# First expert pair's rows by one-hot matmuls, and experts chosen over 32 masked logits, in a two-block transformer kernel

## Chip, cores and metric

One core of a Trainium2 chip. The metric is device time in microseconds; the times of the kernel before are three runs.

## What is computed

The reference runs 512 tokens of width 1024 through a first block (forgetting attention, retention, memory cross-attention), then through a second block: a gated delta-net mixer, and a mixture of experts. The change lies in that last part:

```python
def hier_moe(h, router_group_w, router_expert_w, w_gate, w_up, w_down):
    group_logits = h @ router_group_w                      # [512, 4]
    group_idx = argmax(group_logits)
    group_prob = softmax(group_logits)[group_idx]
    exp_logits = (h @ router_expert_w).reshape(N, 4, 8)[group_idx]
    top_p, top_local = top_k(softmax(exp_logits), 2)
    gate = group_prob * top_p / sum(top_p)
    expert_id = group_idx * 8 + top_local                  # 2 of 32 experts per token
    ...                                                    # tokens sorted by expert
    y = (silu(x_e @ w_gate[e]) * (x_e @ w_up[e])) @ w_down[e]
    out[token] += gate * y
```

Here h is x after an RMS norm; the sum over experts is added to x, and a last RMS norm gives the output. Everything is float32.

## The kernel before, in words

The kernel is written by hand, with one instruction stream for each engine and semaphores between them; nothing is reordered by a compiler. The order on each engine is the order of its function (`block.sync`, `block.gpsimd`, `block.scalar`, `block.vector`, `block.tensor`).

*Router.* After the norm (x normalized is `xn` for token tiles 0 and 1, `xn_b` for 2 and 3; `xn_b` lies at the address `o_f`), TensorE makes 4 + 32 logits for each token (L533 to L535 in `router_logits`), turns them into columns (L2123) and raises `r_mm`. VectorE then chooses: `first_max` is five linked operations (maximum, is-equal, times weights, maximum, is-equal), and `tt` (L1622) and `red` (L1625) are the linked two-operand operation and reduction; "linked" means that the next instruction waits for a semaphore that this one raises. It finds the group (`goh`), selects that group's 8 logits into `sel` (four products and a reduction), searches `sel` twice, and expands the two results to one-hots `E0`, `E1` over 32 experts (eight products); `E` is their sum and raises `r_E` (L1661). TensorE sums `E` over all earlier tokens (L2188 to L2195), which gives each token its rank within each expert, in PB[1] (`r_rk`). VectorE works out from it (L1679 to L1701) the slot of each token and expert choice in a table, `di` (`r_dst`).

*Table and gather.* Each expert has 64 slots (CAP) of an HBM table of (token number, gate). POOL scatters 8 x 128 entries into it (L700), reloads the table twice into SBUF (`ix`, L704), VectorE makes from it `ix2` (tokens of each pair of experts), `ixf`, `hg` (half the gate of each slot) and the one-hot `G` that puts results back to tokens (L1745 to L1747, L1724, from `toks`, a row of token numbers that SyncE loads at L596). POOL then gathers, for each of 16 pairs of experts, 2 x 64 rows of normalized x from an HBM copy `scr_h` into `xs` (L711; empty slots are out of bounds and move nothing). The gathers of pairs 0 and 1 go out at once, that of pair p waits for the transposes of pair p - 2.

*Experts.* TensorE transposes a pair's rows (`transpose_next`, L2202, semaphore `x_tr`), ACT and VectorE copy halves of it to `xT` (L1091 `x_ca`, L1712 `x_cd`). Each expert has 6 weight panels of 1024 KB: four gate/up (L2211) and two down (L2225). VectorE's `hidden_mid` (L1719) multiplies the hidden values of an expert by `hg`, and TensorE transposes them (L2218) between gate/up panels 1 and 2 of the next expert, waiting for `h_mid`. `combine` (L2237) adds a pair's result to x by `G`. The pair's transposes for p + 1 come after the gate/up panels of the even expert e = 2p.

*Panel stream.* SyncE issues the 192 panels in order of use into 17 SBUF slots (`m_a`, `m_b`, `m_c`, `m_d`; slot 16 is `m_d`, also at `o_f`). The first 17 go out when their room is free; panel n >= 17 waits for `m_mm` >= n - 16, that is for TensorE to be done with panel n - 17:

```python
                if n == 16:
                    for par in range(2):
                        sp.wait_ge(hn_st[par], 16 * NT // 2)
                if n >= NSLOT:
                    sp.wait_ge(m_mm, n - NSLOT + 1)
                load_panel(e, j, n, m_full[n % NSLOT])
```

*End.* After the last expert, ACT squares and sums x for each tile (L1139) and takes the root (L1140), VectorE scales (L1800, L1801), SyncE stores (L620). A branch for experts with over 64 tokens stands before that on every engine.

Of the kernel before, what the change touches and what calls it, by code (L numbers as in the profile page):

```python
# [7 lines left out]
ALU = mybir.AluOpType  # L8
ACT = mybir.ActivationFunctionType
# [174 lines left out]
def program(nc, A, out):  # L184
# [69 lines left out]
    with ExitStack() as ctx:  # L254
# [106 lines left out]
        xT, _ = at("xT", [P, 2, KD, P], offset=o_hT + 8192)  # L361

        def m_slot(n):
            s = n % NSLOT
            if s < 14:
                return m_a[:, s, :] if s < 6 else m_b[:, s - 6, :]
            return m_c[:, s - 14, :] if s < 16 else m_d[:]
# [23 lines left out]
        hg, _ = at("hg", [P, NB], offset=o_tg + 64 + 4 * NB)  # L391
        assert o_tg + 64 + 8 * NB <= oi + 4 * KD * N_END

        fld, c0 = {}, 0
        for name, n in (("L", 36), ("gs", 4), ("ge", 4), ("gw", 4), ("goh", 4), ("t4", 32), ("sel", 8), ("w8", 8),
                        ("oh0", 8), ("oh1", 8), ("E0", 32), ("E1", 32), ("E", 32), ("tm", 32)):
            fld[name] = rb[:, c0:c0 + NT * n].rearrange("p (t n) -> p t n", t=NT)
            c0 += NT * n
# [8 lines left out]
        cx = col(NOV + 1)  # L407
        assert c0 <= 2048
        gates = tgb[:, :, 1]
        ba = gs[:, 0:32].rearrange("p (c n) -> p c n", c=4)  # L410
# [98 lines left out]
        x_g = [sem("x_g0"), sem("x_g1")]  # L509
        h_th, h_sl, h_mid, h_tr, h_cp, y_ev = [sem(n) for n in ("h_th", "h_sl", "h_mid", "h_tr", "h_cp", "y_ev")]  # L510
        y_lo, h_G, c_mm, c_add = [sem(n) for n in ("y_lo", "h_G", "c_mm", "c_add")]
        s_out = sem("s_out")
# [45 lines left out]
        def _(sp):  # L558
# [30 lines left out]
            for n, (e, j) in enumerate(PANELS):  # L589
                if n == 5:  # L590
                    sp.wait_ge(mm_done, o2_first + 8)
                if n == 6:
                    sp.wait_ge(mm_done, NSTEP)
                if n == 12:
                    sp.wait_ge(r_mm, 1)
                    sp.dma_start(toks[:], A["toks"].broadcast_to([P, S])).then_inc(s_tok, 16)  # L596
                if n == 16:
                    for par in range(2):
                        sp.wait_ge(hn_st[par], 16 * NT // 2)
                if n >= NSLOT:  # L600
                    sp.wait_ge(m_mm, n - NSLOT + 1)
                load_panel(e, j, n, m_full[n % NSLOT])
# [28 lines left out]
        def _(pool):  # L631
# [82 lines left out]

            for p in range(NPAIR):
                if p >= 2:
                    pool.wait_ge(x_tr, p - 1)
                gather(P, p % 2, ix2[:, p:p + 1], x_g[p % 2])
# [11 lines left out]
        def _(act):  # L730
# [358 lines left out]

            def x_copy_act(buf):  # L1090
                return act.activation(xT[:, buf, 0:4, :].rearrange("p a b -> p (a b)"), PB[0][:], ACT.Copy)  # L1091

# [8 lines left out]

            act.wait_ge(x_tr, 1)
            x_copy_act(0).then_inc(x_ca, 1)
            for e in range(NE + 1):
                if e:
                    act.wait_ge(h_tr, e)
                    mT_copy((e - 1) % 2).then_inc(h_cp, 1)
                if e < NE:
                    act.wait_ge(m_mm, PANEL_NO[e, 3] + 1)
                    if e >= 2:  # L1110
                        act.wait_ge(h_mid, e - 1)
                    tanh_half(e % 2).then_inc(h_th, 1)
                if e % 2 == 0 and e // 2 + 1 < NPAIR:
                    p = e // 2 + 1
                    act.wait_ge(x_tr, p + 1)
                    x_copy_act(p % 2).then_inc(x_ca, 1)
                if e:
                    act.wait_ge(m_mm, PANEL_NO[e - 1, 5] + 1)
                    if e >= 3:
                        act.wait_ge(c_mm, 4 * ((e - 1) // 2))  # L1120
                    y_copy((e - 1) % 2).then_inc(y_ev, 1)
            with act.register("act_nov") as r:
                act.reg_load(r, ov[0:1, NOV:NOV + 1])
                with act.If(act.snap(r) > 0):
                    with act.Fori(0, NOV) as b:
# [19 lines left out]
        def _(dve):  # L1145
# [481 lines left out]
            def wide(a, n):  # L1627
                return a.unsqueeze(2).broadcast_to([P, NT, n])

            def first_max(values, n, mx_, w, oh, weights):  # L1630

# [11 lines left out]

            ge = F["t4"].rearrange("p t (g e) -> p t g e", g=NG)
            for g in range(NG):
                tt(ge[:, :, g, :], F["L"][:, :, NG + EPG * g:NG + EPG * (g + 1)],
                   F["goh"][:, :, g:g + 1].broadcast_to([P, NT, EPG]), ALU.mult)
            red(F["sel"], F["t4"].rearrange("p t (g e) -> p t e g", g=NG), ALU.add)
            w8 = rowc[:, R_W8:R_W8 + EPG]
            first_max(F["sel"], EPG, m0, F["w8"], F["oh0"], w8)  # L1650
            link(dve.scalar_tensor_tensor(F["sel"], F["oh0"], NEG, F["sel"], ALU.mult, ALU.add))
            first_max(F["sel"], EPG, m1, F["w8"], F["oh1"], w8)
            dve.wait_ge(r_e, 1)
            dve.tensor_tensor(de, m1, m0, ALU.subtract).then_inc(r_g, 1)

            for i in range(2):
                Ei = F[f"E{i}"]
                for g in range(NG):
                    tt(Ei[:, :, EPG * g:EPG * (g + 1)], F[f"oh{i}"],
                       F["goh"][:, :, g:g + 1].broadcast_to([P, NT, EPG]), ALU.mult)  # L1660
            dve.tensor_tensor(F["E"], F["E0"], F["E1"], ALU.add).then_inc(r_E, 1)  # L1661

# [9 lines left out]
            tt(gates[:, 4:8], gates[:, 0:4], de, ALU.mult)  # L1672
            for i in range(2):

                tt(F["tm"], F[f"E{i}"], rowc[:, R_I32:R_I32 + NE].unsqueeze(1).broadcast_to([P, NT, NE]), ALU.mult)
                red(ek[:, 4 * i:4 * i + 4], F["tm"], ALU.add)

            dve.wait_ge(r_rk, 1)
            link(dve.tensor_copy(cnt, PB[1][:, NT * NE:(NT + 1) * NE]))  # L1679
            link(dve.tensor_scalar(ovc, cnt, -1.0 - HALF, 1.0 / CAP, ALU.add, ALU.mult))  # L1680
# [3 lines left out]
            tt(ove, ovi, ovc, ALU.subtract)  # L1684
            for i in range(2):
                Ei, sl = F[f"E{i}"], slice(4 * i, 4 * i + 4)
                tt(F["tm"], Ei, PB[1][:, 0:NT * NE].rearrange("p (t n) -> p t n", t=NT), ALU.mult)
                red(rk[:, sl], F["tm"], ALU.add)
                tt(F["tm"], Ei, ove.unsqueeze(1).broadcast_to([P, NT, NE]), ALU.mult)
                red(ovk[:, sl], F["tm"], ALU.add)  # L1690
            link(dve.tensor_scalar(qk_, rk, -HALF, 1.0 / CAP, ALU.add, ALU.mult))
# [9 lines left out]
            dve.tensor_copy(di[:], tq).then_inc(r_dst, 1)  # L1701

            c7 = cmp7.rearrange("p (j e) -> p j e", j=NOV)
            tt(c7, ovi.unsqueeze(1).broadcast_to([P, NOV, NE]),
# [5 lines left out]

            def x_copy_dve(buf):
                return dve.tensor_copy(xT[:, buf, 4:8, :].rearrange("p a b -> p (a b)"), PB[1][:])  # L1712

# [36 lines left out]
            slot_rows(1, 1)  # L1750
            dve.wait_ge(x_tr, 1)
            x_copy_dve(0).then_inc(x_cd, 1)
            for e in range(NE + 1):
# [16 lines left out]
                hidden_mid(e % 2, e).then_inc(h_mid, 1)  # L1770
                if e % 2 == 0 and e // 2 + 1 < NPAIR:
                    p = e // 2 + 1
                    dve.wait_ge(x_tr, p + 1)
                    x_copy_dve(p % 2).then_inc(x_cd, 1)
# [34 lines left out]
        def _(pe):  # L1809
# [449 lines left out]
            def transpose_next(p):  # L2259
                pe.wait_ge(x_g[p % 2], 16 * (p // 2 + 1))  # L2260
                if p:
                    pe.wait_ge(x_ca, p)
                    pe.wait_ge(x_cd, p)
                if p >= 3:
                    pe.wait_ge(c_add, 8 * (p - 2))
                pair_transpose(p % 2).then_inc(x_tr, 1)

            pe.wait_ge(r_dst, 1)
            transpose_next(0)
            for e in range(NE + 1):  # L2270
# [6 lines left out]
                for j in range(4):  # L2277
# [9 lines left out]
                    if e % 2 and e >= 3:  # L2287
                        pair_combine((e - 3) // 2, j)
                if e % 2 == 0 and e // 2 + 1 < NPAIR:
                    transpose_next(e // 2 + 1)  # L2290
                if e:
# [10 lines left out]
            with pe.register("pe_nov") as r:  # L2302
                pe.reg_load(r, ov[0:1, NOV:NOV + 1])
                with pe.If(pe.snap(r) > 0):
                    with pe.Fori(0, NOV) as b:
                        pe.wait_ge(x_g[0], b * 16 + (8 * NPAIR + 16))
                        pe.wait_ge(c_add, b * 8 + 8 * NPAIR)
# [90 lines left out]
```

## Time and profile before

| what | value |
|---|---|
| median of 3 runs (lowest, highest) | 1966.63 us (1966.19, 1968.82) |
| the profiled execution | 1973.07 us |
| its span, first to last instruction | 1971.1 us |
| mean granted TensorE clock | 0.959 |
| PE, DVE, ACT, POOL busy | 91%, 48%, 31%, 4% |
| bytes moved, mean | 326.17 MB, 165 GB/s |
| expert panels, each | 1024.0 KB |

Busy shares are means over the whole span. A row of the trace gives the start in us from the span's start, the duration, the line of the kernel, the operation, output <- input tiles and shapes; a float32 matmul is two records. PE is TensorE's matmul, PEld its weight load, DVE is VectorE, ACT ScalarE, POOL GpSimd, SP SyncE. In the chain of waits "DMA" is a transfer that was waited for.

### The profile page before, as it was taken

The numbers are of one execution on the slowest core, as the hardware profiler recorded it, in microseconds if no ns is written. First come the engines' busy times: TensorE is split into PE (matmuls) and PEld (weight loads), VectorE is DVE, ScalarE is ACT, GpSimd is POOL, SyncE is SP. The second block draws the span as 40 slices with busy tenths as digits, with TensorE's granted clock in tenths as the row PEclk, the third lists the DMA queues.
The fourth block names the chain that finished last, engine by engine and source line by source line (L and its number), as shares of the span: only waits on it lengthen the run. The fifth ranks groups of instructions, "written<-read, shape, count | busy, mean of one in ns | idle before, by whom it ended". The sixth has DMA issues, their size and how long they took to land.

```text
span 1971.1 us, 23226 instructions
## 1 busy us (share of the span) xinstructions
PE 1799.6 (91%) x9382; PEld 1274.0 (65%) x9382; DVE 939.3 (48%) x1564; ACT 606.6 (31%) x1073; POOL 79.8 (4%) x90
## 2 busy tenths in 40 slices
PE   5999999999988999999995889988957999999996
PEld 4978888888867877777763668778842333333332
DVE  4344555455564554544555565654661333333334
ACT  5433233333333323333244554423320111111102
POOL 0000000000000000000000000052011000000000
PEclk8999999999988999999996989989978999999999
DMA  5612222122312112222221122300276999999995
GB/s 197 214 65 86 86 75 97 69 92 97 118 43 96 65 65 97 75 95 77 75 78 40 43 86 86 107 1 12 118 304 256 420 420 420 420 420 420 420 421 242
DMA packets 50894, 326.17 MB, mean 165 GB/s; under 512 B 8224, under 2 KB 8272, under 8 KB 14176
## 3 DMA queue, kind: packets, MB, share of 16 engines
q1 hardware_dynamic: 44320, 305.65, 39.4%
q0 software_dynamic: 6320, 17.95, 2.7%
q8 instruction: 76, 1.25, 0.2%
q10 hardware_dynamic: 144, 1.05, 0.1%
q14 instruction: 34, 0.28, 0.0%
HBM read 323.50 MB, written 5.31 MB: 167 GB/s over the span
## 4 chain that ended last, share of the span: by engine, by line
PE 72%; DMA 11%; DVE 8%; ACT 5%; issue 3%; POOL 1%; SPq 0%; DVEq 0%; ACTq 0%; POOLq 0%
PE PJ L533 15%; PE PJ L535 15%; PE PJ L534 15%; PE PJ L2211 7%; DMA m_b<-in_w_moe 4%; DMA m_a<-in_w_moe 4%; PE PJ L2225 3%; PE PB L2237 2%; PE PB L1973 2%; DMA m_c<-in_w_moe 1%; PE PB L2038 1%; PE PB L1934 1%; PE PB L1966 1%; PE PB L2052 1%; DVE x L1357 1%
## 5 line engine op out<-in xcount | busy, mean ns | idle before, releaser
L533 PE MATMUL PJ<-hT_hi,w_hi 128*128 128x512 f32 x832 | 343.8, 413 | 7.5 <-DVE x L1357 6.1
L535 PE MATMUL PJ<-hT_hi,w_lo 128*128 128x512 f32 x832 | 327.0, 393 | 0.0
L1158 DVE TENSOR_TENSOR w_lo<-w_raw,w_hi 128x1024 fp32r<-128x1024 f32 (+1 forms) x224 | 228.2, 1031 | 207.3 <-ACT w_hi L752 207.0
L534 PE MATMUL PJ<-hT_lo,w_hi 128*128 128x512 f32 x832 | 326.8, 393 | 0.0
L752 ACT ACTIVATE w_hi<-w_raw 128x1024 fp32r<-128x1024 f32 (+1 forms) x224 | 196.1, 899 | 14.9 <-PE PJ L535 13.6
L533 PEld LDWEIGHTS PJ<-hT_hi,w_hi 128*128 128x128 f32 x832 | 158.1, 190 | 48.3 <-issue 16.1
L534 PEld LDWEIGHTS PJ<-hT_lo,w_hi 128*128 128x128 f32 x832 | 158.2, 190 | 36.8 <-issue 6.1
L535 PEld LDWEIGHTS PJ<-hT_hi,w_lo 128*128 128x128 f32 x832 | 157.6, 189 | 34.6
L808 ACT ACTIVATE sc<-sc,stats 128x256 f32<-128x256 f32 (+2 forms) x80 | 43.4, 542 | 326.1 <-DVE stats L1238 326.1
L1737 DVE TENSOR_TENSOR x<-x,PB 128x512 f32<-128x512 f32 x128 | 82.0, 683 | 113.0 <-PE PB L2237 112.9
L533 PE MATMUL PJ<-w_hi,oT_hi 128*128 128x512 f32 x256 | 109.6, 428 | 8.7 <-DVE oT_lo L1282 8.7
L2211 PE MATMUL PJ<-m_b,xT 128*64 128x512 f32 x472 | 111.2, 599 | 3.6 <-DMA m_b<-in_w_moe 3.6
L533 PE MATMUL PJ<-w_hi,hT_hi 128*128 128x256 f32 x384 | 110.2, 287 | 3.0 <-DVE rt L1316 3.0
L1357 DVE TENSOR_TENSOR x<-x,PJ 128x1024 f32<-128x1024 f32 x80 | 97.2, 1215 | 31.4 <-PE PJ L535 31.1
L535 PE MATMUL PJ<-w_hi,hT_lo 128*128 128x256 f32 x384 | 108.6, 283 | 0.0
L534 PE MATMUL PJ<-w_lo,hT_hi 128*128 128x256 f32 x384 | 108.6, 283 | 0.0
L535 PE MATMUL PJ<-w_hi,oT_lo 128*128 128x512 f32 x256 | 102.8, 401 | 0.0
L534 PE MATMUL PJ<-w_lo,oT_hi 128*128 128x512 f32 x256 | 102.7, 401 | 0.0
L2211 PE MATMUL PJ<-m_a,xT 128*64 128x512 f32 x376 | 90.1, 608 | 4.8 <-DMA m_a<-in_w_moe 4.0
L533 PEld LDWEIGHTS PJ<-w_hi,hT_hi 128*128 128x128 f32 x384 | 73.5, 191 | 7.7 <-DVE rt L1316 3.8
L534 PEld LDWEIGHTS PJ<-w_lo,hT_hi 128*128 128x128 f32 x384 | 73.6, 192 | 0.3
L535 PEld LDWEIGHTS PJ<-w_hi,hT_lo 128*128 128x128 f32 x384 | 73.5, 192 | 0.0
(386 smaller groups left out, 2712.5 us busy)
## 6 DMA issues: line engine op xcount, KB each, us to landing
w_raw<-in_w_all SPq DMA_DIRECT2D x92, 1024.0 KB, 4.8
m_b<-in_w_moe SPq DMA_DIRECT2D x88, 1024.0 KB, 26.9
m_a<-in_w_moe SPq DMA_DIRECT2D x71, 1024.0 KB, 26.6
m_c<-in_w_moe SPq DMA_DIRECT2D x22, 1024.0 KB, 27.1
m_d<-in_w_moe SPq DMA_DIRECT2D x11, 1024.0 KB
aux<-scr_c POOLq DMA_DIRECT2D x6, 512.0 KB, 4.6
aux<-in_decay POOLq DMA_DIRECT2D x6, 512.0 KB, 4.3
gbc<-in_gains POOLq DMA_DIRECT2D x4, 512.0 KB, 6.7
```

The lines of the kernel that those rows point to most:

```text
L533: pe.matmul(dst, lh, rh, start=start, stop=False)
L534: pe.matmul(dst, lh, rl, start=False, stop=False)
L535: return pe.matmul(dst, ll, rh, start=False, stop=stop)
L752: act.activation(w_hi[:, n % SPLIT, j * w:(j + 1) * w], w_raw[:, n % RAW, j * w:(j + 1) * w], ACT.Copy).then_inc(hi_done, 1)
L808: act.activation(sc[:, k % 2, 0:un["w"]], sc[:, k % 2, 0:un["w"]], ACT.Exp, bias=mx[:, k % 2:k % 2 + 1], accum_out=rsum[:, k % 2:k % 2 + 1 ...
L1158: dve.tensor_tensor(w_lo[:, n % SPLIT, j * w:(j + 1) * w], w_raw[:, n % RAW, j * w:(j + 1) * w], w_hi[:, n % SPLIT, j * w:(j + 1) * w].bit ...
L1357: dve.tensor_tensor(x[:, c, :], x[:, c, :], pj[:], ALU.add).then_inc(freed_dve, 1)
L1737: dve.tensor_tensor(xc, xc, banks[c][:], ALU.add).then_inc(c_add, 1)
L1973: last = pe.matmul(PO[:, i * P:(i + 1) * P], lhs, pT[:, k % 2, a * P:(a + 1) * P], start=(a == 0), stop=(a == w // P - 1))
L2211: last = pe.matmul(PJ[0][c * CAP:(c + 1) * CAP, S * i:S * i + S], xT[:, buf, k, half * CAP:(half + 1) * CAP], w[:, kk * D + c * S:kk * D + ...
L2225: last = pe.matmul(PJ[1][c * CAP:(c + 1) * CAP, S * i:S * i + S], mT[:, i, kk * P + j * CAP:kk * P + (j + 1) * CAP], w[:, kk * D + c * S:k ...
L2237: last = pe.matmul(banks[c][:], G[rows, i, t * P:(t + 1) * P], y[rows, i, :], start=(m == 0), stop=(m == len(parts) - 1))
```

## The change

- For the first pair of experts, VectorE makes one-hots of the ranks (`OH`, eight operations of 128x64: token t's rank in expert i, times E), and TensorE multiplies `xn` by them: 8 x 4 products of 128x128x128 into PB[2] and PB[3], which gives the transposed rows directly. The gather and the transposes of pair 0 go away. All other pairs still use the table.
- SyncE waits for these products (`x_tr` >= 1) ahead of panel 16, since slot 16 lies on `xn_b`.
- Pair 1's transposes and copies move from after expert 0's gate/up panels to after expert 1's.
- The search for the two experts runs over all 32 logits with those of other groups pushed down by 1e30.
- VectorE's order: `E` first, then the difference for the gates; products and reductions for both choices are merged; the one-hots wait for `toks` and stand ahead of the slot arithmetic; the copy of the first pair stands behind `di`.
- ACT runs one Sqrt ahead of the last norm.

```diff
 def next_pair(e):
+    if e == 1:
+        return 1
+    return e // 2 + 1 if e >= 2 and e % 2 == 0 and e // 2 + 1 < NPAIR else 0
...
+OH, _ = at("OH", [P, NT, P], offset=o_hT + 8192 + 4 * KD * P)
+E01 = rb[:, o_E:o_E + 8 * NE].rearrange("p (i t n) -> p i t n", i=2, t=NT)
+tm2 = rb[:, o_E + 12 * NE:o_E + 20 * NE].rearrange("p (i t n) -> p i t n", i=2, t=NT)
...
 if n == 16:                                     # SyncE, panels
+    sp.wait_ge(x_tr, 1)
     for par in range(2):
         sp.wait_ge(hn_st[par], 16 * NT // 2)
...
-for p in range(NPAIR):                          # POOL, gathers
-    if p >= 2:
+for p in range(1, NPAIR):
+    if p >= 3:
         pool.wait_ge(x_tr, p - 1)
     gather(P, p % 2, ix2[:, p:p + 1], x_g[p % 2])
...
-x_copy_act(0).then_inc(x_ca, 1)                 # ACT
+x_copy_act(0, PB[2]).then_inc(x_ca, 1)
...
+link(act.activation(sd[:, 0:1], epst, ACT.Sqrt))
 for t in range(NT):
     act.wait_ge(c_add, 8 * (NPAIR - 1) + 2 * t + 2)
...
+dve.wait_ge(n_lo, 2 * tiles_before[7])          # VectorE
+link(dve.tensor_scalar(w32[:], rowc[:, R_I32:R_I32 + NE], -1.0, float(NE), ALU.mult, ALU.add))
...
-for g in range(NG):
-    tt(ge[:, :, g, :], F["L"][:, :, NG + EPG * g:NG + EPG * (g + 1)],
-       F["goh"][:, :, g:g + 1].broadcast_to([P, NT, EPG]), ALU.mult)
-red(F["sel"], F["t4"].rearrange("p t (g e) -> p t e g", g=NG), ALU.add)
-first_max(F["sel"], EPG, m0, F["w8"], F["oh0"], w8)
-link(dve.scalar_tensor_tensor(F["sel"], F["oh0"], NEG, F["sel"], ALU.mult, ALU.add))
-first_max(F["sel"], EPG, m1, F["w8"], F["oh1"], w8)
+link(dve.tensor_scalar(F["goh"], F["goh"], -1.0, -NEG, ALU.add, ALU.mult))
+tt(Lm.rearrange("p t (g e) -> p t g e", g=NG),
+   F["L"][:, :, NG:NG + NE].rearrange("p t (g e) -> p t g e", g=NG),
+   F["goh"].unsqueeze(3).broadcast_to([P, NT, NG, EPG]), ALU.add)
+first_max(Lm, NE, m0, F["w32"], F["E0"], w32[:])
+link(dve.scalar_tensor_tensor(Lm, F["E0"], NEG, Lm, ALU.mult, ALU.add))
+first_max(Lm, NE, m1, F["w32"], F["E1"], w32[:])
+dve.tensor_tensor(F["E"], F["E0"], F["E1"], ALU.add).then_inc(r_E, 1)
 dve.wait_ge(r_e, 1)
 dve.tensor_tensor(de, m1, m0, ALU.subtract).then_inc(r_g, 1)
-for i in range(2):
-    Ei = F[f"E{i}"]
-    for g in range(NG):
-        tt(Ei[:, :, EPG * g:EPG * (g + 1)], F[f"oh{i}"],
-           F["goh"][:, :, g:g + 1].broadcast_to([P, NT, EPG]), ALU.mult)
-dve.tensor_tensor(F["E"], F["E0"], F["E1"], ALU.add).then_inc(r_E, 1)
...
+def per_token(o, row):
+    tt(tm2, E01, row, ALU.mult)
+    red(o.rearrange("p (i t) -> p i t", i=2), tm2, ALU.add)
...
 dve.wait_ge(r_rk, 1)
+link(dve.tensor_copy(F["r01"], rank[:, :, 0:2]))
+dve.wait_ge(s_tok, 16)
+for t in range(NT):
+    for i in range(2):
+        dve.tensor_scalar(OH[:, t, i * CAP:(i + 1) * CAP], toks[:, 0:CAP], F["r01"][:, t, i:i + 1],
+                          F["E"][:, t, i:i + 1], ALU.is_equal, ALU.mult).then_inc(r_oh, 1)
 link(dve.tensor_copy(cnt, PB[1][:, NT * NE:(NT + 1) * NE]))
...
-for i in range(2):
-    Ei, sl = F[f"E{i}"], slice(4 * i, 4 * i + 4)
-    tt(F["tm"], Ei, PB[1][:, 0:NT * NE].rearrange("p (t n) -> p t n", t=NT), ALU.mult)
-    red(rk[:, sl], F["tm"], ALU.add)
-    tt(F["tm"], Ei, ove.unsqueeze(1).broadcast_to([P, NT, NE]), ALU.mult)
-    red(ovk[:, sl], F["tm"], ALU.add)
+per_token(rk, rank.unsqueeze(1).broadcast_to([P, 2, NT, NE]))
+per_token(ovk, all_tokens(ove))
...
 dve.tensor_copy(di[:], tq).then_inc(r_dst, 1)
+dve.wait_ge(x_tr, 1)
+x_copy_dve(0, PB[3]).then_inc(x_cd, 1)
...
-pe.wait_ge(r_dst, 1)                            # TensorE
-transpose_next(0)
+for t in range(NT):
+    pe.wait_ge(n_xn, tiles_before[6] + t + 1)
+pe.wait_ge(r_oh, 2 * NT)
+for k in range(KD):
+    for t in range(NT):
+        last = pe.matmul(PB[2 + k // 4][:, (k % 4) * P:(k % 4 + 1) * P],
+                         xn_t(6, t)[:, k * P:(k + 1) * P], OH[:, t, :], start=(t == 0), stop=(t == NT - 1))
+last.then_inc(x_tr, 1)
 for e in range(NE + 1):
...
-    if e % 2 == 0 and e // 2 + 1 < NPAIR:
-        transpose_next(e // 2 + 1)
+    if next_pair(e):
+        transpose_next(next_pair(e))
```

## Rows read from the trace of the kernel before

**Rows 1.** Stretches: length, busy PE, PEld, DVE, ACT, POOL; clock, DMA share, GB/s.

```profile
1456.00:1459.00 3.00, 0.00 (x0) 0.00 (x0) 2.59 (x14) 0.60 (x2) 0.00 (x0) 1.00 1.03 425
1460.00:1472.00 12.00, 2.77 (x12) 2.63 (x12) 10.34 (x50) 0.20 (x1) 0.00 (x0) 0.50 1.02 425
1476.00:1498.00 22.00, 5.68 (x20) 2.94 (x22) 2.29 (x7) 0.60 (x1) 9.27 (x11) 0.52 0.16 40
1498.00:1499.00 1.00, 1.00 (x8) 0.36 (x6) 0.00 (x0) 0.00 (x0) 0.00 (x0) 1.00 0.68 98
1500.00:1720.00 220.00, 220.00 (x1106) 81.32 (x1104) 71.96 (x128) 26.98 (x57) 8.93 (x9) 1.00 1.01 420
1720.00:1930.00 210.00, 199.40 (x978) 70.19 (x976) 66.77 (x118) 22.68 (x48) 3.97 (x4) 1.00 1.01 420
```

**Rows 2.** SyncE's instructions in order of time: start, us, line, operation.

```profile
1455.41 0.33 SPq L596 DMA_DIRECT2D toks<-in_toks  x1
...
1458.62 0.33 SPq L584 DMA_DIRECT2D m_d<-in_w_moe  x1
1497.68 2.04 SPq L584 DMA_DIRECT2D m_a<-in_w_moe  x2
```

**Rows 3.** The chain of waits around the hole: start, us, what.

```profile
1481.56 2.10 DMA scr_tab<-tg,di
...
1487.77 3.59 DMA xs<-scr_h,ix
...
1491.49 1.96 PE PB L2202 x8
...
1494.27 8.53 PE PJ L2211 x32
1502.80 1.03 PE PB L2202 x8
...
1507.78 3.58 PE PJ L2211 x16
```

**Rows 4.** VectorE in order of time, router to expert 0.

```profile
1456.80 0.17 DVE L1642 TENSOR_TENSOR rb<-rb 128x16 f32<-128x16 f32 x1
...
1462.53 0.29 DVE L1661 TENSOR_TENSOR rb<-rb 128x128 f32<-128x128 f32 x1
...
1465.75 0.19 DVE L1679 COPY rb<-PB 128x32 f32<-128x32 f32 x1
...
1467.11 0.29 DVE L1622 TENSOR_TENSOR rb<-rb,PB 128x128 f32<-128x128 f32 x1
...
1471.51 0.17 DVE L1701 CAST di<-rb 128x8 int32<-128x8 f32 x1
...
1487.44 0.88 DVE L1724 TENSOR_SCALAR G<-toks,ixf 128x512 fp32r<-128x512 f32 x2
...
1503.71 0.48 DVE L1719 SCALAR_TENSOR_TENSOR mid<-msl,hg,PJ 128x256 f32<-128x256 f32 x1
```

**Rows 5.** The tile toks: its readers (ns), and its load.

```profile
L1724 DVE TENSOR_SCALAR G<-toks,ixf x32: 477/480/486, 1487.4 to 1945.6; 128x512 fp32r<-128x512 f32 x32
...
DMA to landing us min/median/max: 9.7/9.7/9.7
```

**Rows 6.** The chain of waits in the delta-net's solve.

```profile
1351.08 3.57 PE PB L2038 x32
```

**Rows 7.** The tile xs: its 16 gathers, issue to landing.

```profile
DMA to landing us min/median/max: 3.4/8.1/8.6
```

**Rows 8.** POOL's DMA queue: 1472 to 1484 us, then 1504 to 1514 us.

```profile
q0 software_dynamic: 256, 0.01, 1.7%
...
q0 software_dynamic: 144, 0.23, 6.0%
```

**Rows 9.** ACT's table load and VectorE's first reciprocal in the last norm.

```profile
1957.42 1.28 ACT L1140 ACT_TABLE_LOAD   x1
...
1962.36 0.16 DVE L1800 RECIPROCAL stats<-stats 128x1 f32<-128x1 f32 x1 [2.36 <-ACT stats L1140]
```

More of the change, by code:

```diff
@@ L361, in program, with next_pair @@
         xT, _ = at("xT", [P, 2, KD, P], offset=o_hT + 8192)
+        def next_pair(e):
+            if e == 1:
+                return 1
+            return e // 2 + 1 if e >= 2 and e % 2 == 0 and e // 2 + 1 < NPAIR else 0
         def m_slot(n):
@@ L391, in program @@
         hg, _ = at("hg", [P, NB], offset=o_tg + 64 + 4 * NB)
-        assert o_tg + 64 + 8 * NB <= oi + 4 * KD * N_END
+        w32, _ = at("w32", [P, NE], offset=o_tg + 64 + 8 * NB)
+        assert o_tg + 64 + 8 * NB + 4 * NE <= oi + 4 * KD * N_END
+        OH, _ = at("OH", [P, NT, P], offset=o_hT + 8192 + 4 * KD * P)
         fld, c0 = {}, 0
-        for name, n in (("L", 36), ("gs", 4), ("ge", 4), ("gw", 4), ("goh", 4), ("t4", 32), ("sel", 8), ("w8", 8),
-                        ("oh0", 8), ("oh1", 8), ("E0", 32), ("E1", 32), ("E", 32), ("tm", 32)):
+        for name, n in (("L", 36), ("gs", 4), ("ge", 4), ("gw", 4), ("goh", 4), ("Lm", 32),
+                        ("w32", 32), ("E0", 32), ("E1", 32), ("E", 32), ("tm", 32), ("tm1", 32), ("r01", 2)):
+            if name == "E0":
+                o_E = c0
             fld[name] = rb[:, c0:c0 + NT * n].rearrange("p (t n) -> p t n", t=NT)
@@ L510, in program @@
         h_th, h_sl, h_mid, h_tr, h_cp, y_ev = [sem(n) for n in ("h_th", "h_sl", "h_mid", "h_tr", "h_cp", "y_ev")]
+        r_oh = sem("r_oh")
         y_lo, h_G, c_mm, c_add = [sem(n) for n in ("y_lo", "h_G", "c_mm", "c_add")]
@@ L1088, in _, with x_copy_act @@
             act.activation(de, de, ACT.Exp).then_inc(r_e, 1)
-            def x_copy_act(buf):
-                return act.activation(xT[:, buf, 0:4, :].rearrange("p a b -> p (a b)"), PB[0][:], ACT.Copy)
+            def x_copy_act(buf, bank=PB[0]):
+                return act.activation(xT[:, buf, 0:4, :].rearrange("p a b -> p (a b)"), bank[:], ACT.Copy)
             def tanh_half(i):
@@ L1112, in _ @@
                     tanh_half(e % 2).then_inc(h_th, 1)
-                if e % 2 == 0 and e // 2 + 1 < NPAIR:
-                    p = e // 2 + 1
+                p = next_pair(e)
+                if p:
                     act.wait_ge(x_tr, p + 1)
@@ L1642, in _ @@
             dve.tensor_tensor(F["gs"], Lg, wide(gmx, NG), ALU.subtract).then_inc(r_g, 1)
-            ge = F["t4"].rearrange("p t (g e) -> p t g e", g=NG)
-            for g in range(NG):
-                tt(ge[:, :, g, :], F["L"][:, :, NG + EPG * g:NG + EPG * (g + 1)],
-                   F["goh"][:, :, g:g + 1].broadcast_to([P, NT, EPG]), ALU.mult)
-            red(F["sel"], F["t4"].rearrange("p t (g e) -> p t e g", g=NG), ALU.add)
-            w8 = rowc[:, R_W8:R_W8 + EPG]
-            first_max(F["sel"], EPG, m0, F["w8"], F["oh0"], w8)
-            link(dve.scalar_tensor_tensor(F["sel"], F["oh0"], NEG, F["sel"], ALU.mult, ALU.add))
-            first_max(F["sel"], EPG, m1, F["w8"], F["oh1"], w8)
+            link(dve.tensor_scalar(F["goh"], F["goh"], -1.0, -NEG, ALU.add, ALU.mult))
+            Lm = F["Lm"]
+            tt(Lm.rearrange("p t (g e) -> p t g e", g=NG),
[5 more added lines that the diff above has]
+            dve.tensor_tensor(F["E"], F["E0"], F["E1"], ALU.add).then_inc(r_E, 1)
             dve.wait_ge(r_e, 1)
             dve.tensor_tensor(de, m1, m0, ALU.subtract).then_inc(r_g, 1)
-            for i in range(2):
-                Ei = F[f"E{i}"]
-                for g in range(NG):
-                    tt(Ei[:, :, EPG * g:EPG * (g + 1)], F[f"oh{i}"],
-                       F["goh"][:, :, g:g + 1].broadcast_to([P, NT, EPG]), ALU.mult)
-            dve.tensor_tensor(F["E"], F["E0"], F["E1"], ALU.add).then_inc(r_E, 1)
             red(gsum, F["ge"], ALU.add)
@@ L1672, in _, with all_tokens @@
             tt(gates[:, 4:8], gates[:, 0:4], de, ALU.mult)
-            for i in range(2):
-                tt(F["tm"], F[f"E{i}"], rowc[:, R_I32:R_I32 + NE].unsqueeze(1).broadcast_to([P, NT, NE]), ALU.mult)
-                red(ek[:, 4 * i:4 * i + 4], F["tm"], ALU.add)
-            dve.wait_ge(r_rk, 1)
+            def per_token(o, row):
+                tt(tm2, E01, row, ALU.mult)
+                red(o.rearrange("p (i t) -> p i t", i=2), tm2, ALU.add)
+            def all_tokens(row):
+                return row.unsqueeze(1).unsqueeze(1).broadcast_to([P, 2, NT, NE])
+            per_token(ek, all_tokens(rowc[:, R_I32:R_I32 + NE]))
+            dve.wait_ge(r_rk, 1)
+            rank = PB[1][:, 0:NT * NE].rearrange("p (t n) -> p t n", t=NT)
+            link(dve.tensor_copy(F["r01"], rank[:, :, 0:2]))
[4 more added lines that the diff above has]
+                                      F["E"][:, t, i:i + 1], ALU.is_equal, ALU.mult).then_inc(r_oh, 1)
             link(dve.tensor_copy(cnt, PB[1][:, NT * NE:(NT + 1) * NE]))
@@ L1684, in _ @@
             tt(ove, ovi, ovc, ALU.subtract)
-            for i in range(2):
-                Ei, sl = F[f"E{i}"], slice(4 * i, 4 * i + 4)
-                tt(F["tm"], Ei, PB[1][:, 0:NT * NE].rearrange("p (t n) -> p t n", t=NT), ALU.mult)
-                red(rk[:, sl], F["tm"], ALU.add)
-                tt(F["tm"], Ei, ove.unsqueeze(1).broadcast_to([P, NT, NE]), ALU.mult)
-                red(ovk[:, sl], F["tm"], ALU.add)
+            per_token(rk, rank.unsqueeze(1).broadcast_to([P, 2, NT, NE]))
+            per_token(ovk, all_tokens(ove))
             link(dve.tensor_scalar(qk_, rk, -HALF, 1.0 / CAP, ALU.add, ALU.mult))
@@ L1701, in _, with x_copy_dve @@
             dve.tensor_copy(di[:], tq).then_inc(r_dst, 1)
+            def x_copy_dve(buf, bank=PB[1]):
+                return dve.tensor_copy(xT[:, buf, 4:8, :].rearrange("p a b -> p (a b)"), bank[:])
+            dve.wait_ge(x_tr, 1)
+            x_copy_dve(0, PB[3]).then_inc(x_cd, 1)
             c7 = cmp7.rearrange("p (j e) -> p j e", j=NOV)
@@ L1709, in _ @@
             dve.tensor_copy(ov[:], cx).then_inc(r_ov, 1)
-            def x_copy_dve(buf):
-                return dve.tensor_copy(xT[:, buf, 4:8, :].rearrange("p a b -> p (a b)"), PB[1][:])
             def hidden_silu(i):
@@ L1750, in _ @@
             slot_rows(1, 1)
-            dve.wait_ge(x_tr, 1)
-            x_copy_dve(0).then_inc(x_cd, 1)
             for e in range(NE + 1):
@@ L1770, in _ @@
                 hidden_mid(e % 2, e).then_inc(h_mid, 1)
-                if e % 2 == 0 and e // 2 + 1 < NPAIR:
-                    p = e // 2 + 1
+                p = next_pair(e)
+                if p:
                     dve.wait_ge(x_tr, p + 1)
@@ L2259, in transpose_next @@
             def transpose_next(p):
[L2260 to L2263, printed above, removed]
+                pe.wait_ge(x_g[p % 2], 16 * ((p + 1) // 2))
+                pe.wait_ge(x_ca, p)
+                pe.wait_ge(x_cd, p)
                 if p >= 3:
@@ L2288, in _ @@
                         pair_combine((e - 3) // 2, j)
-                if e % 2 == 0 and e // 2 + 1 < NPAIR:
-                    transpose_next(e // 2 + 1)
+                if next_pair(e):
+                    transpose_next(next_pair(e))
                 if e:
@@ L2305, in _ @@
                     with pe.Fori(0, NOV) as b:
-                        pe.wait_ge(x_g[0], b * 16 + (8 * NPAIR + 16))
+                        pe.wait_ge(x_g[0], b * 16 + 8 * NPAIR)
                         pe.wait_ge(c_add, b * 8 + 8 * NPAIR)
```

## The prediction

> **What bounds the kernel now.** I read the stretches first. From 1500 us to 1930 us the DMA share is 1.01 at 420 GB/s, and TensorE is idle for 210 - 199.40 = 10.6 us of the last 210 [rows 1]. The expert panels are the bound of everything behind 1500 us: 192 panels of 1024 KB, 2.50 us each at 420 GB/s; with the gathers' bytes between them I use 2.55 us. The same view shows a hole: between 1476 and 1498 us the DMA share is 0.16. SyncE's queue says why [rows 2]. Panel 16, the last that finds a free slot, is issued at 1458.62, and the next at 1497.68, when the first panel has been multiplied and slot 0 is free. So the panel stream stops when 17 panels are in, and what ends the hole is the first gate/up panel. The chain of waits [rows 3] tells what that panel waits for: eight scatters (the last issued at 1481.56 and landed at 1483.66), the reload of the table, the gather (3.59 us), the transposes (1.96 us), a copy, and then L2211. The kernel's end is the data start of any panel k behind the hole plus (192 - k) x 2.55 us, plus a tail. Data begin some 1.0 us after an issue (my estimate: issued at 1497.68, and the stretch 1498 to 1499 moves 98 GB/s [rows 1, 2]). Before: 1498.7 + 175 x 2.55 = 1944.9 us for the last panel.
>
> **The change, part by part.**
>
> *Choice of experts over 32 masked logits.* From the end of the group stage (1456.97) to the end of E (1462.82) lie 5.85 us [rows 4]: four products, a reduction, two searches over 8 columns, eight products for E0 and E1. In their place come one 128x16 operation (0.17, and 0.20 with its link [rows 4]), eleven 128x128 ones for the mask and the two searches, one more for the masked update, all at the cadence 0.32 that the linked 128x128 rows have (1467.11 shows 0.29 busy), and E: 0.20 + 12 x 0.32 + 0.30 = 4.3 us. E is ready 1.5 us earlier, at 1461.3. The new w32 row is computed while VectorE waits for the router's transposes: nothing. The moved subtraction and the gate work (nine small operations of 0.17 and their links, 1.8 us) now come after E together with the merged product and reduction (256 elements: 0.16 + 0.27 = 0.43 each by the slope from 4 to 128 columns, four times over the kernel against eight of 0.29). They end near 1464.0, and the rank sums, which take 1465.75 - 1462.82 = 2.9 us [rows 4], are ready at 1464.2: hidden.
>
> *toks.* VectorE now waits for it before the one-hots. It is issued at 1455.41 and lands 9.7 us later [rows 2, 5]: 1465.1. One copy of the ranks (0.2) ends at 1464.4, so 0.7 us of the gain is lost here. Queued behind this wait is all slot arithmetic, and thus the scatters.
>
> *Eight one-hots, 128x64.* No row of this size. Bounds: 0.06 us (an eighth of the 128x512 row of 0.48) to 0.23 us each; the nearest row is the 128x32 copy of 0.19 [rows 4, 5]. They are not linked, so their ends overlap; I take 0.17 each, 1.4 us, bounds 0.5 to 1.8. PE may start at 1466.6.
>
> *One-hot matmuls.* 8 x 4 float products 128x128x128, each two records. The Neumann steps at L2038 do the same form at full clock: 32 records in 3.57 us [rows 6], so 64 are 7.1 us. But TensorE's clock is at 0.50 of full here [rows 1]. The nearest restart is the one before: eight transposes took 1.96 us against 1.03 later, and the first 32 records of L2211 took 8.53 us against 2 x 3.58 (16 at 1507.78) [rows 3], so the restart cost 0.9 + 1.4 = 2.3 us. I take 7.1 + 2.3 = 9.4 us; bounds 7.1 (full clock) and 14.3 (half clock throughout). x_tr rises at 1476.0. The Trainium skill, TensorE: Matmul & The Clock Gate, Part 4: PE-mode transpose, says that transposes do not count as busy the way matmuls do; by that only the 1.4 us would be lost, and the sum would gain 0.9 us.
>
> *SyncE's new wait.* Panel 16 moves from 1458.62 to behind x_tr. That takes one panel (2.5 us) out of the prefetch, but it lands in the stream without waiting for a multiplied panel: issue at 1476.05 instead of panel 17's 1497.68, 21.6 us earlier. Nothing else is queued behind it on SyncE. Slot 0 comes free at 1476.0 + 0.83 + 1.8 = 1478.7, just as panel 16's data end near 1479.6, so no bubble.
>
> *The table.* It still feeds pair 1 and up, and it feeds hg, the gate that expert 0's mid needs. VectorE's slot work starts at 1466.5, is 0.6 us cheaper, and ends near 1471.7, as before (1471.51 + 0.17) [rows 4]. POOL's work keeps its time. Before, the trip ended with G at 1488.3 and in a quiet DMA system. Now panels flow from 1477.1. A gather lands in 3.4 us when quiet and 8.1 when not [rows 7], 4.7 us for 144 packets; a scatter is 256 / 8 = 32 packets [rows 8], so 1.05 us on the last scatter and 2.1 on the two table loads: 3.1 us. hg and G end at 1491.4, expert 0's mid at 1492.4 (before 1504.19 [rows 4]).
>
> *What is late next.* PE does experts 0 and half of 1 by 1476.85 + 7.16 + 3.58 = 1487.6 and then waits 4.8 us for mid. It has freed six slots, so SyncE has seven panels to stream (16 to 22): until 1477.1 + 7 x 2.5 = 1494.7, plus 0.6 us for each of two gathers (0.23 MB of rows [rows 8]) that before ran in the hole, 1495.9. The seventh slot comes free at 1492.4 + 0.5 + 1.8 to 3.6 = 1495.6; its data start at 1496.6. Lost: 1.2 + 0.7 us. PE is then 11.5 us ahead of before (expert 1 and pair 1's transposes done near 1499.8, against 1507.78 + 3.58) and has 10.6 us of idle time to give: 22 us, more than is asked. The DMA stays the bound.
>
> *Tail.* ACT's table for Sqrt (1.28 us at 1957.42) is loaded early. But the load ends at 1958.70, and VectorE's first reciprocal starts only at 1962.36 [rows 9], in a stretch with its branch. Taken as nothing; bounds 0 and 1.3. The gather of pair 0 that goes away was in the hole.
>
> **Sum.** 21.6 - 2.5 (panel 16) - 1.9 - 0.2 (spacing of the next slots) = 17.0 us. Crosscheck: 1496.6 + 169 x 2.55 = 1927.6 against 1944.9: 17.3. The profiled execution took 1973.07 us and becomes 1956.1. It stands 6.4 us above the median of the runs (1966.63), so for the median I say 1949.6.
>
> **Rivals.**
> *A, the table starves.* If each of the five scatters that meet the stream pays what a gather pays (4.7 us in turn), they last until the stream runs dry near 1495, mid ends at 1503.5, panel 23's data start at 1507.7, and the last panel ends at 1507.7 + 431 = 1938.7: 6.2 us gained, 1960.4 in the median. For it: the rows of the gather. Against: 32 packets instead of 144, and POOL's own pace of 1.3 us for each scatter. The Trainium skill, DMA: Bandwidth & Descriptors, Queues, rings and completion order, speaks against the change here: each DMA engine goes round its queues packet by packet, so a small transfer waits behind 8 KB ones; the trace agrees for the gather, and nothing in it yet shows the scatters under load.
> *B, the clock stays low through the one-hot matmuls,* or PE's 11.5 us and not the DMA set the end. 4.9 us later: about 12 us gained, 1954.6. For it: with PE idle the clock was 1.00 from 1456 to 1459 and 0.50 from 1460 on, through the rank sums [rows 1], and PE idles again before the one-hots.
> *C, slower.* The trip of A without relief: five scatters pay 4.7 in turn after the stream has run dry too (23.5 us), mid at 1514.9, data of panel 23 at 1519.1, end 1950.1: 5.2 us slower, 1971.8. It decides once mid ends after 1509.7 (panel 23's data at 1513.9 give the old end). Against: a dry stream competes with nothing.
> *D, nothing changes:* if the hole were hidden by something that I do not see behind it. The share of 1.01 throughout speaks against it. 1966.6.
> *E, better:* nothing lost to the table or gathers and the tail's 1.3 us: 19.1 + 1.3 = 20.4 us, 1946.2.
>
> **Chances.** Forecast 0.69, A 0.09, B 0.14, C 0.025, D 0.025, E 0.03. About 0.2% (3.9 us) is what a measurement of this kernel can tell from no change. Faster 0.95, same 0.025, slower 0.025. The range goes from E with a little scatter, 1945.5, over B to 1958.0, which takes in the bounds of clock, one-hots and toks, and leaves out A, C and D.
>
> **What would show it.** Right: E ready near 1461.3; one-hot matmuls from 1466.6 to 1476.0, the clock rising inside them; SyncE's panel 16 there and panel 17 near 1478.7; the hole of 1476 to 1498 cut to about 4 us, with a dent near 1496; PE waiting on hidden mid at 1487 to 1492; DMA share 1.01 after that and the last panel's wait 17 us earlier. Wrong: one-hot matmuls over 12 us; scatters landing late and a second hole behind panel 22; PE without idle time behind 1720 us; an end that does not follow the panel stream.

## The result and the profile after

| | before | changed |
|---|---|---|
| median of 6 runs each | 1968.61 us | 1960.05 us |
| lowest, highest | 1966.19, 1970.45 | 1958.57, 1962.73 |
| profiled execution, its span | 1973.07, 1971.1 | 1960.07, 1958.2 |
| ratio of the times | | 0.9952, 95% interval 0.9942 to 0.9963 |

The kernel became 8.6 us faster by the medians. I had said 17.0 us (1949.6), and 1960.05 lies above my range too.

The two profiled spans differ by 12.9 us, but not all of that is the change's. VectorE's copy of the router's logits, the first instruction behind code that the change did not touch, starts at other times in the two profiles. The row of the kernel before (VectorE in order of time is the view, start and duration first), then that of the changed one:

```profile
1455.42 0.31 DVE L1639 COPY rb<-PB 128x144 f32<-128x144 f32 x1 [4.17 <-PE PB L2123]
```

```profile
1452.70 0.31 DVE L1657 COPY rb<-PB 128x144 f32<-128x144 f32 x1 [4.06 <-PE PB L2144]
...
1458.26 0.29 DVE L1670 TENSOR_TENSOR rb<-rb 128x128 f32<-128x128 f32 x1
...
1462.49 1.87 DVE L1700 TENSOR_SCALAR OH<-toks,rb 128x64 f32<-128x64 f32 x8 [0.85 <-DMA toks<-in_toks]
...
1469.28 0.17 DVE L1720 CAST di<-rb 128x8 int32<-128x8 f32 x1
...
1494.82 0.48 DVE L1742 SCALAR_TENSOR_TENSOR mid<-msl,hg,PJ 128x256 f32<-128x256 f32 x1
```

So 2.7 us of the difference lie ahead of the change; the changed kernel's second profile, below, shows that this stretch varies by itself. From here on I count from that copy, "the copy" for short. From the copy to the end of the span it is 1971.1 - 1455.42 = 515.7 us before and 1958.2 - 1452.70 = 505.5 us changed: the change is worth 10.2 us in the profiles, which agrees with the 8.6 of the medians given their scatter.

SyncE's instructions in the changed kernel, against [rows 2]:

```profile
1473.26 0.33 SPq L597 DMA_DIRECT2D m_d<-in_w_moe  x1
1476.03 8.91 SPq L597 DMA_DIRECT2D m_a<-in_w_moe  x6
1499.70 14.99 SPq L597 DMA_DIRECT2D m_b<-in_w_moe  x8
```

Panel 16 goes out 20.6 us behind the copy, panel 17 at 23.3; before, panel 17 went out at 42.3. The hole's end did move as planned. But after panel 22 (the sixth of the m_a group) nothing goes out for 14.8 us, until 1499.70. The stretches show the second hole (columns as in [rows 1]):

```profile
1480.00:1482.00 2.00, 2.00 (x12) 0.86 (x10) 0.00 (x0) 0.38 (x1) 0.45 (x1) 1.00 0.94 214
1494.00:1495.00 1.00, 0.00 (x0) 0.00 (x0) 0.96 (x4) 0.00 (x0) 1.00 (x1) 0.50 0.27 107
1499.00:1500.00 1.00, 1.00 (x4) 0.23 (x2) 0.00 (x0) 0.00 (x0) 0.00 (x0) 0.50 0.00 0
1501.00:1502.00 1.00, 1.00 (x6) 0.23 (x2) 0.00 (x0) 0.00 (x0) 0.00 (x0) 0.77 0.74 254
...
1720.00:1930.00 210.00, 202.23 (x998) 71.81 (x994) 68.82 (x122) 22.90 (x49) 3.99 (x4) 1.00 1.01 420
```

The panel stream runs dry at 1494 and is back only after 1501. The last row shows what bounds the end: TensorE is still idle for 7.8 us of the 210 behind 1720, and the DMA share is 1.01. The chain of waits says who held panel 6, whose slot panel 23 needs:

```profile
1479.48 6.49 DMA scr_tab<-tg,di
...
1486.84 5.87 DMA ix<-scr_tab
...
1495.36 0.69 PE PB L2239 x2
1496.05 6.28 PE PJ L2232 x16
```

The last scatter lands 6.49 us after its issue, against 2.10 in [rows 3], and the table's reload takes 5.87 us. Expert 0's hidden values then wait for the gates, TensorE for them, and the first 16 records of L2232 (panels 6 and 7) take 6.28 us, against 3.58 us at full clock: the granted clock is 0.50 until 1501 and rises in the stretch behind it.

### The profile page after: what moved, and what is told of

Read it like the earlier page. It is cut to its first block, busy times and chain, and to the rows that moved or that the text cites. A ratio compares the mean times of both kernels' runs of the same rounds, so it can differ in the third digit from the quotient of the medians.

```text
span 1958.2 us, 23333 instructions
## 1 busy us (share of the span) xinstructions
PE 1802.5 (92%) x9438; PEld 1279.5 (65%) x9438; DVE 939.5 (48%) x1557; ACT 606.5 (31%) x1074; POOL 79.1 (4%) x89
## 3 DMA queue, kind: packets, MB, share of 16 engines
q10 hardware_dynamic: 144, 1.05, 0.1%
## 4 chain that ended last, share of the span: by engine, by line
PE 73%; DMA 9%; DVE 9%; ACT 5%; issue 4%; POOL 1%; SPq 0%; DVEq 0%; ACTq 0%; POOLq 0%
PE PJ L546 15%; PE PJ L548 14%; PE PJ L547 14%; PE PJ L2232 8%; PE PJ L2246 4%; DMA m_b<-in_w_moe 3%; DMA m_a<-in_w_moe 3%; PE PB L2258 3%; PE PB L1994 2%; DMA m_c<-in_w_moe 1%; PE PB L2059 1%; PE PB L1955 1%; PE PB L1987 1%; PE PB L2073 1%; DVE x L1372 1%
## 5 line engine op out<-in xcount | busy, mean ns | idle before, releaser
L2232 PE MATMUL PJ<-m_b,xT 128*64 128x512 f32 x472 | 113.6, 612 | 2.8 <-DMA m_b<-in_w_moe 2.8
L2232 PE MATMUL PJ<-m_a,xT 128*64 128x512 f32 x376 | 88.1, 599 | 3.0 <-DMA m_a<-in_w_moe 2.0
L2232 PEld LDWEIGHTS PJ<-m_b,xT 128*64 128x64 f32 x472 | 31.8, 139 | 65.1 <-issue 59.6
```

Of the source, the lines that this page charges most:

```text
L2232: last = pe.matmul(PJ[0][c * CAP:(c + 1) * CAP, S * i:S * i + S], xT[:, buf, k, half * CAP:(half + 1) * CAP], w[:, kk * D + c * S:kk * D + ...
```

## The experiments

All medians of a group are against the kernel before on the same chip (1970.68 in the first group of four, 1969.81 in the second). They scatter by more than the effects here, so the profile of each is read from the copy to the end:

| run | span | copy at | copy to end | median, ratio's 95% interval |
|---|---|---|---|---|
| before | 1971.1 | 1455.42 | 515.7 | |
| changed | 1958.2 | 1452.70 | 505.5 | 1960.05, 0.9942 to 0.9963 |
| changed, again | 1954.9 | 1449.13 | 505.8 | 1960.29, 0.9941 to 0.9969 |
| choice only | 1962.5 | 1449.12 | 513.4 | 1968.74, 0.9976 to 1.0002 |
| busy wait | 1953.2 | 1449.12 | 504.1 | 1958.52, 0.9926 to 0.9965 |
| held panels | 1960.9 | 1451.44 | 509.5 | 1965.05, 0.9958 to 0.9982 |
| iota | 1953.9 | 1449.31 | 504.6 | 1960.46, 0.9934 to 0.9968 |
| gates by products | 1956.4 | 1452.81 | 503.6 | 1959.31, 0.9929 to 0.9957 |
| gates and pair 1's indices | 1954.0 | 1453.26 | 500.7 | 1956.21, 0.9918 to 0.9948 |
| without the Sqrt | 1958.6 | 1452.71 | 505.9 | 1961.35, 0.9947 to 0.9973 |

**The changed kernel again.** No edit.

> The changed kernel again, to see how much one profile differs from the next. By the profiles so far the stretch ahead of the router (up to VectorE's copy of the logits) varies by 6 us between executions of the same code, and the rest does not: from that copy to the end of the span 515.7 us before and 505.5 us changed. Expected: 505.5 within 0.5 us, and a median 8 to 10 us under the kernel before.

505.8 us from the copy, while the copy itself started 3.6 us earlier than in the first profile. The one visible difference inside is TensorE's clock: the one-hot products took 10.3 us here (1461.08 to 1471.36) and 8.7 in the first profile, and it cost the end 0.3 us only. Differences of 0.3 us between profiles mean nothing below; that size comes from this one pair, so it is a rough one.

**The choice of experts alone.** The one-hots, their products and the moved waits are taken out of the changed kernel:

```diff
...
-pe.wait_ge(r_oh, 2 * NT)
-for k in range(KD):
-    for t in range(NT):
-        last = pe.matmul(PB[2 + k // 4][...], xn_t(6, t)[...], OH[:, t, :], ...)
-last.then_inc(x_tr, 1)
+pe.wait_ge(r_dst, 1)
+transpose_next(0)
...
```

> Only the choice over 32 logits, VectorE's new order and merged products, and the early Sqrt; pair 0 by table, gather and transposes as before. The table's trip is on the chain that ends the hole in the panel stream, so what VectorE saves counts in full: 1.5 us up to E and 0.6 us in the slot arithmetic, 2.1 us faster than the kernel before. The rival, that the slot arithmetic was hidden behind something, gives 0.

2.3 us from the copy to the end, where 2.1 was expected. The median's gain is 1.9 us with an interval that contains 1, so the medians alone don't show it. By the profiles the operations of VectorE on the way to the scatters count in full, and of the change's 10.2 us some 8 belong to the one-hot products.

**TensorE kept busy while it waits.**

```diff
 if j == 2 and e:
+    if e == 1:
+        for _ in range(40):
+            pe.matmul(PB[0][:, 0:P], ident, ident, start=True, stop=True)
     pe.wait_ge(h_mid, e)
```

> The changed kernel, with 40 idle products of the identity (80 records, some 8.9 us) on TensorE while it waits for expert 0's hidden values. Theory 1 (the second hole is ended by panel 6's release, and TensorE's half clock makes that late): the 16 records of expert 1's second half take 3.6 us in place of 6.28, panel 23 is issued 1.8 us earlier, and the end comes 1.8 to 2.7 us earlier than in the changed kernel. Theory 2 (the end follows TensorE's start or something else behind the hole): 0, within 1 us.

The chain of waits, and then SyncE's queue:

```profile
1492.50 3.58 PE PJ L2232 x16
```

```profile
1494.41 14.04 SPq L597 DMA_DIRECT2D m_b<-in_w_moe  x8
```

The 16 records are back at 3.58 us. Panel 23 goes out 45.3 us behind the copy in place of 47.0, and the end comes 1.4 us earlier: a little under the expected 1.8, far from theory 2's 0. So the half clock costs about 1.4 us, and what frees panel 6 earlier moves the end nearly one for one.

**Panels held until the table is in.**

```diff
 if n == 16:
+    sp.wait_ge(r_ix, 32)
     sp.wait_ge(x_tr, 1)
```

> The changed kernel, but panel 16 and all behind it wait until the table is back in SBUF. Theory 1 (the scatters and the table's reload land late because panels flow): the last scatter lands 2.1 us after its issue in place of 6.5, the reload 2.0 in place of 5.9, expert 0's mid ends 8.2 us earlier. The stream then restarts 11 to 12 us later with 176 panels and no second hole: last panel at 1484 + 1 + 176 x 2.55 = 1934, 2 us slower than the changed kernel. Rival (the landings are late for a reason of their own, such as the earlier start): landings stay near 6 us and the time grows by 8 us or more.

The chain of waits in that run:

```profile
1478.53 2.20 DMA scr_tab<-tg,di
...
1481.61 2.05 DMA ix<-scr_tab
...
1484.85 8.42 DMA xs<-scr_h,ix
```

With no panels under way the last scatter lands in 2.20 us and the reload in 2.05, as before the change. Expert 0's hidden values are ready 34.8 us behind the copy (1485.77 + 0.48) in place of 42.6, 7.8 us earlier. The slow landings are the panel stream's doing. The end is 4.0 us later than in the changed kernel; I expected 2. SyncE's queue, and the GB/s of this run in slices of 1.75 us from 1460 to 1530, show most of the reason:

```profile
1483.67 0.33 SPq L597 DMA_DIRECT2D m_d<-in_w_moe  x1
```

```profile
GB/s 406 435 426 407 440 89 1 1 1 1 11 1 14 14 225 426 414 421 419 417 440 421 417 417 419 417 431 412 426 435 407 421 403 421 426 412 431 421 421 421
```

Panel 16 went out 32.2 us behind the copy, 0.9 us later than the expected 1484 (31.3 us). The changed kernel's panel 23 went out at 47.0, which by 2.55 us for each panel is worth a panel 16 at 29.15: 3.1 us of the 4.0. The gather of pair 1, 8.42 us and now itself under the stream, also made TensorE wait. But the stream moved 403 GB/s or more in every slice behind its restart, so nothing shows that this wait cost the end anything. The last 0.9 us stay open.

**Token numbers from an iota.**

```diff
+pool.iota(ti64[:], [[1, CAP]], base=0, channel_multiplier=0).then_inc(r_set, 1)
...
+link(dve.tensor_copy(tf64[:], ti64[:]))
...
-dve.wait_ge(s_tok, 16)
...
-dve.tensor_scalar(OH[...], toks[:, 0:CAP], ...)
+dve.tensor_scalar(OH[...], tf64[:], ...)
```

> The changed kernel with the 64 token numbers of the one-hots made by POOL's iota before the router, so that VectorE does not wait for the load of toks. The wait of 0.85 us goes, one-hots, slot arithmetic, scatters and the one-hot products all start 0.85 us earlier: 0.8 to 0.9 us faster than the changed kernel by theory 1 and 2; 0 if something else stands just behind toks.

0.9 us earlier than the first profile of the changed kernel, as expected, and 1.2 earlier than the second. The wait for `toks` was on the path.

**Gates and tokens of pair 0 from products.** VectorE makes each token's weight for experts 0 and 1, and TensorE picks them by slot with 16 small products behind expert 0's gate/up panels; pair 1's transposes stand behind expert 0's down panels.

```diff
+for i in range(2):
+    for c in range(2):
+        for t in range(NT):
+            last = pe.matmul(PB[0][c * CAP:(c + 1) * CAP, 2 * i:2 * i + 2],
+                             OH[:, t, i * CAP:(i + 1) * CAP], R0[:, t, i:i + 2], ...)
+last.then_inc(r_h0, 1)
...
-if next_pair(e):
+if next_pair(e) and e != 1:
     transpose_next(next_pair(e))
...
+if e == 1:
+    transpose_next(1)
```

> The changed kernel, with the gates and token numbers of pair 0's slots from 16 more small products of the one-hots (so experts 0 and 1 no longer wait for the table), and pair 1's transposes behind expert 0's down panels. Theory 1 (the table's trip and the gather under the panel stream are late): TensorE frees ten panels in place of six before it waits, but then it waits for pair 1's gather, which is issued 41 us after the logits' copy and lands some 8 us later; panel 27's data start at 57 us, and the end is 1 to 2 us earlier than in the changed kernel (503.5 to 504.5 us from the copy). Rival (only expert 0's wait for its gates matters): the second hole goes and 6 to 7 us are gained.

503.6 us: 1.9 us earlier than changed, within the expectation, and nothing like the 6 to 7 us of the rival. The wait had moved on. TensorE's row:

```profile
1502.49 1.97 PE L2251 MATMUL PB<-cst,xs 128*128 128x128 f32 x8 [7.51 <-DMA xs<-scr_h,ix]
```

**The same, with pair 1's indices from products too.** One-hots of experts 2 and 3 (eight more operations of VectorE behind `di`), four products that give pair 1's token numbers by slot, and the gather of pair 1 ahead of the table's reload, together with the iota.

```diff
+for t in range(NT):
+    last = pe.matmul(PB[0][:, 4:6], OH2[:, t, :], R0[:, t, 0:2], start=(t == 0), stop=(t == NT - 1))
+last.then_inc(r_id, 1)
...
+pool.wait_ge(r_i1, 1)
+gather(P, 1, ix1[:, 0:1], x_g[1])
 pool.wait_ge(r_sc, 128)
...
-for p in range(1, NPAIR):
+for p in range(2, NPAIR):
```

> The kernel of the last run, with the iota for the token numbers, and the token indices of pair 1 from four more small products of one-hots of experts 2 and 3, so that pair 1 is gathered ahead of the table's reload. Theory 1: nothing on TensorE waits for the table before expert 2's hidden values; ten panels are freed by 42 us, pair 1's rows are there, panel 26 and 27 are issued before the stream runs dry, and the second hole goes: 497.5 us from the copy to the end, 18 us less than before and 8 less than changed. Theory 2 (TensorE's lead is too small, the end follows it): 501 or more.

```profile
1477.00:1479.00 2.00, 2.00 (x13) 0.72 (x10) 0.00 (x0) 0.00 (x0) 1.58 (x2) 1.00 1.07 316
1479.00:1481.00 2.00, 2.00 (x12) 0.82 (x9) 0.00 (x0) 0.00 (x0) 1.51 (x2) 1.00 1.04 352
1491.00:1500.00 9.00, 7.95 (x42) 3.22 (x40) 2.82 (x8) 1.58 (x3) 2.11 (x2) 1.00 1.01 417
```

The second hole is gone: the share is 1.01 from 1491 to 1500 and 1.01 to 1.02 after that. The end is 500.7 us behind the copy, 15.0 us less than before and 4.8 less than changed, in the median 1956.21. This is the fastest version of the study. It misses the expected 497.5 by 3.2 us, and stands 0.3 us short of the 501 that theory 2 gave. The rows show a part of what is missing: from 1477 to 1481, with the last scatters under way, the stream moves 316 and 352 GB/s at a share of 1.04 to 1.07, not 420, some 0.8 us in these 4 us. Over the 25.55 us from the start of panel 16's data (1474.45) to 1500 it moves 376 GB/s on average; the kernel before moved 405 over as long a stretch behind its own restart (1498.70 to 1524.30). That makes 1.8 us of the 3.2; the rest stays open. Theory 2 is not what held it, though its number came close: the share stays at 1.01 or more from 1500 to 1920, and TensorE, busy throughout from 1500 on, waits for panels from the stretch 1715 to 1720 on. So the stream set the end.

**Without the early Sqrt.**

```diff
-link(act.activation(sd[:, 0:1], epst, ACT.Sqrt))
```

> The changed kernel without the early Sqrt. Forecast's step: the table load of 1.28 us lies beside VectorE's branch, so 505.5 us from the copy to the end, within 0.3 us. Rival: it was on the path, 506.8 us.

505.9 us, 0.4 and 0.1 us behind the two profiles of the changed kernel and 0.9 short of the rival. VectorE's idle time ahead of the first reciprocal is 2.40 us without the Sqrt, and 2.24 and 2.45 in the two profiles with it:

```profile
1949.90 0.16 DVE L1820 RECIPROCAL stats<-stats 128x1 f32<-128x1 f32 x1 [2.40 <-ACT stats L1154]
```

## Why the prediction was wrong

Each step in us behind the copy, with the forecast's times less 1455.42 and the profile's less 1452.70:

| step | forecast | measured |
|---|---|---|
| E ready | 5.9 | 5.9 |
| one-hots begin, end | 9.7, 11.1 | 9.8, 11.7 |
| one-hot products last | 9.4 | 8.7 |
| panel 16, panel 17 issued | 20.6, 23.3 | 20.6, 23.3 |
| `di` written | 16.3 | 16.8 |
| last scatter landed | 29.3 | 33.3 |
| table in SBUF | 34.3 | 40.0 |
| expert 0's hidden values | 37.0 | 42.6 |
| panel 23 issued | 40.2 | 47.0 |
| end | 498.7 | 505.5 |

*What held.* The bound was the panel stream, the hole was ended by the first gate/up panel, the 21.6 us by which the restart moves was 21.7, TensorE's clock rose inside the products, the Sqrt bought nothing, and the wait for `toks` cost 0.85 us where 0.7 was said. Up to `di` every step is within 0.7 us of the forecast.

*The step that failed* is the price of the table's trip under the panel stream: "1.05 us on the last scatter and 2.1 on the two table loads: 3.1 us". I took the 4.7 us that a gather pays under load, divided it by its 144 packets and charged a scatter for its 32. Measured are 6.49 - 2.10 = 4.4 us for the last scatter and 5.87 - 2.04 = 3.8 for the reload: a small transfer pays about what a large one does, once for each trip. The held panels show that it is the stream's doing. That is 5.1 us of the 6.8 by which panel 23 was late. Another 0.5 us is the later `di` (eight one-hots at 0.23 us each, my upper bound, where I took 0.17). The last 1.2 us lie between hidden values and panel 23's issue, 4.4 us in place of 3.2. TensorE ran at half clock for all of panel 6, where I had taken the middle of both clocks: 0.9 us. The busy wait, which takes the half clock away, gives 1.4 us of the end back. In the forecast the stream stood dry for 0.7 us ahead of panel 23 already, so nothing cushioned the 6.8. In the terms of the sum it is the 1.9 us lost there that was mis-sized: it became 1.9 + 6.8 = 8.7, and 21.7 - 2.5 - 8.7 - 0.2 = 10.3 us, against 10.2 measured. Of the signs that I had named for being wrong, scatters that land late with a second hole behind panel 22 came true.

*The rivals.* What happened is rival A in kind and half of it in size: hidden values at 42.6 us behind the copy, where the forecast had 37.0 and A 48.1. That A's time, 1960.4, is the measured median within 0.4 us is luck: it is 6.2 us taken from a median of 1966.63, and the kernel before has 1968.61 beside the changed one's 1960.05. A's own mechanism (each of five scatters pays in turn) was wrong: they overlap (the eight land 2.1 to 6.5 us after their issues), and the last one pays once. B did not happen: the products took 8.7 and 10.3 us in two profiles, under its 14.3, and TensorE, idle for 7.8 us behind 1720, did not set the end.

The Trainium skill, DMA: Bandwidth & Descriptors, Queues, rings and completion order, has each DMA engine take turns between its queues by whole packets, with some 9 to 17 descriptors in one. The prediction took the profile's records of 8 KB for such packets (87 of the stream's move 0.70 MB from 1479 to 1481 in the last version). Each of these records takes 0.31 us at a sixteenth of 420 GB/s. If such a record is one descriptor, a single turn of the stream lasts 2.8 to 5.3 us (an estimate from the page's figure), whatever the small transfer's size. The measured 4.4, 3.8 and 4.7 us lie in that range. That this is the mechanism isn't shown: the held panels show that the stream makes the landings late, and not how.

*The range.* It should have reached to A, since the only row on a small transfer under load (4.7 us) was divided by a factor that no row supported. I had the two ends in hand: 1.05 and 4.7 us per trip. The upper end taken for both trips (9.4 us less 3.1) would have given 6.3 us less gain, 10.7 us, and 10.2 was measured. That sum is made with the result known.

## What to carry over

A transfer on the critical path that is moved from a quiet DMA system into one that streams is best priced by the nearest transfer that the trace shows under load, in full and once per dependent trip; scaling it down by bytes or packets was what failed here. When a wait that stops a stream is removed, follow the stream to the next buffer that frees: the gain is what the next wait leaves, and here panel 16 and the six freed slots, at 2.5 us each, said how long the next wait might be without cost. And compare profiles from a common instruction just ahead of the change, where the code in front of it varies by more than the effect.

## What I had not expected

- The stretch ahead of the router, nearly the same instructions in all kernels, ends between 1449.12 and 1455.42 us in ten profiles. Behind it, two profiles of the changed kernel differ by 0.3 us. So the scatter of the times seems to come from the front of the kernel; the executions without a profile can't show it.
- Under the panel stream, landings rise by 4.4 us (scatter, 32 packets), 3.8 us (table, 24 KB), and 4.7 us (gather, 144 packets), nearly the same.
- While the last scatters are under way the stream is slower, though the DMA engines are no less busy: 214 GB/s at a share of 0.94 in one stretch of 2 us of the changed kernel, 316 and 352 GB/s in the version with pair 1's indices from products. That the scatters cause it is likely by the timing alone; no run takes them away.
- In two profiles of the same code the 64 records of the one-hot products took 8.7 and 10.3 us: the records went from some 0.22 to 0.11 us apart 3 us after their start in the one and 6 us in the other.
